# Memory work, query rotation and output banks in another order, and a fifth split-weight slot, in a hybrid encoder block on eight cores

## The chip, the cores and the metric

One Trainium2 chip, eight cores. Every core computes its own 256 of the 2048 tokens, with 64 tokens more ahead of them for the attention window, and reads all weights itself; the cores exchange nothing. The metric is the device time of the slowest core in microseconds (us).

## The reference

One layer of a hybrid block, all in float32. Three branches share one projection of the normed input, are gated and merged, and a squared-ReLU feed-forward part follows:

```python
h = rms_norm(x, attn_norm_g)
q_a, k_a, v_a, z_b, q_m = jnp.split(h @ w_in, IN_SPLITS, axis=-1)
o_a = swa_sink_attention(rope(q_a, positions), rope(k_a, positions), v_a, sinks)   # chunks of 64, window 128
o_b = spatial_gating(jax.nn.gelu(z_b), ln_g, ln_b, w_s, b_s)
k_m, v_m = jnp.split(rms_norm(mem, mem_norm_g) @ w_mem_kv, 2, axis=-1)             # 256 memory tokens
o_m = memory_cross_attention(q_m, k_m, v_m)
gates = jax.nn.sigmoid(h @ w_gate + b_gate)                                        # 3 x 1024
merged = sum over the three of gates * (o @ its rows of w_branch)
x = x + merged @ w_out
x = x + jnp.square(jax.nn.relu(rms_norm(x) @ w_ff1)) @ w_ff2
return rms_norm(x, final_norm_g)
```

D_MODEL is 1024, the feed-forward width 4096.

## The kernel before

**Precision.** A float32 product is made of three products in a reduced format (fp32r): each operand is split into a high part and a low part, and high x high, high x low and low x high are summed (lines 231 to 233).

**Strips.** The weights come as 120 strips of 128 x 1024 numbers, the first four with the input x. From strip 4 on, a strip goes through one pipeline: SyncE loads it into one of four tiles RAW (line 195) once VectorE is done with the strip four before it; ScalarE writes the high part W_hi (split_hi, line 560) once TensorE is done with the strip that held the slot; VectorE writes the low part W_lo = RAW - W_hi (split_lo, line 805); TensorE multiplies. There are four slots of W_hi and W_lo, so ScalarE is at most four strips ahead of TensorE, and VectorE three (LO_AHEAD).

**Stages.** Strips 0 to 11 are the projection (4: last queries, 5: values, 6 to 9: the gating input z, 10 and 11: memory queries). Strips 12 to 15 multiply the memory M (12 and 13 the values, line 268, each with one half of M; 14 and 15 the keys). Strips 16 to 39 are the 24 gates. Strips 40 to 47 are the branch products, 48 to 55 the output projection (line 463, two high products in one matmul of 512 columns, and line 464), 56 on the feed-forward part.

**Order.** Nothing schedules this kernel: each engine runs a list written out by hand, and semaphores hold the lists together. In the gates there is a slot for each gate g. TensorE multiplies the gate's strip, ahead of it at fixed gates comes a piece of attention (swa_scores line 348, swa_turn, swa_pv, and likewise for the memory). VectorE takes the gate's product out of PSUM (evict, line 863), does at fixed g a piece of something else, and splits strip 16 + g + LO_AHEAD. ScalarE first splits strip 16 + g + W_SLOTS, then makes the gate's tanh (line 658), then pieces of attention. The products of two gates lie in two PSUM banks in turn; VectorE may take out gate g once the tanh of gate g - 2 is made.

**Memory.** ScalarE scales the eight parts of mem into the high part of M (mem_hi, line 569), VectorE makes the low parts (mem_low, line 816), and TensorE needs the parts one after another. The sum of squares of mem is folded by VectorE in three steps (mem_fold, line 847), turned into a per-token sum by two matmuls (token_stat, line 285, ahead of gate 1), scaled by ScalarE, raised to -1/2 by GpSimd (line 1240), spread by two transposes (line 274, ahead of gate 3) and copied by ScalarE to mem_rstd_bc (line 728).

**Rotation.** ScalarE makes the sine and cosine of the angles (lines 631 to 634), VectorE scales them (scale_angles, lines 888 and 889), turns the keys (turn_keys, lines 894 to 897) and the queries in three steps of 1024 columns (turn_queries, lines 903, 905 and 908). Line 908 releases swa_scores(0), ahead of gate 2.

**Merging.** In the branch stage VectorE multiplies three branch products by their gates (terms, line 1131), GpSimd sums the three (lines 1270 and 1272; VectorE for the last), ScalarE makes the high part and VectorE the low part of merged (lines 747 and 1136). The output projection runs its first two strips together, the last two of eight products of each at the end, and each later strip waits until the sum of the strip two before it is taken out (lines 755 and 1161), as there are two banks.

Of the kernel before, what the change touches and what calls it, by code (L numbers as in the profile page):

```python
# [23 lines left out]
P = 128  # L24
# [31 lines left out]
RAW_SLOTS, W_SLOTS = 4, 4  # L56
WARM = 7
LO_AHEAD = W_SLOTS - 1
# [25 lines left out]
def build(nc, xw, memT, early, weights, small, gfin, yT):  # L84
    ctx = ExitStack()
    with ctx:
# [24 lines left out]
        ang, turns, COS, SIN = (sb(n, [P, TH]) for n in ("ang", "turns", "COS", "SIN"))  # L111
        x_rows, x_rstd_bc = sb("x_rows", [P, 3 * P]), sb("x_rstd_bc", [P, TH])
        mem_rows, mem_rstd_bc = sb("mem_rows", [P, MEM]), sb("mem_rstd_bc", [P, MEM])
# [5 lines left out]
        probsT, ff_rows = sb("probsT", [P, 1024]), sb("ff_rows", [P, 4 * T])  # L119
# [53 lines left out]
        def place(h):  # L173
            return 2 * (h % 2) + h // 2

# [50 lines left out]
        def _(pe):  # L226
# [183 lines left out]
            for g in range(GATES):  # L410
# [142 lines left out]
        def _(act):  # L553
            def split_hi(s):
# [4 lines left out]
                act.wait_ge(sig["strip_done"], s - W_SLOTS + 1)  # L559
# [72 lines left out]
            act.activation(turns[:], ang[:], ACT.Abs).then_inc(sig["trig"], 1)  # L632
            act.wait_ge(sig["trig"], 2)
            act.activation(COS[:], turns[:], ACT.Sin, bias=col(C_HALFPI), scale=-1.0).then_inc(sig["trig"], 1)
            split_hi(13)
            for k in range(4, KC):
                mem_hi(k)
# [8 lines left out]
            for s in range(16, 20):  # L646
                split_hi(s)
# [65 lines left out]
            for g in range(GATES):  # L713
# [9 lines left out]
                if g == 0:  # L723
                    act.wait_ge(sig["mem_stat"], 1)
                    mean_square(bank(4, MT), ST_MEM_MS, MT, sig["mem_ms"])
                if g == 2:
                    act.wait_ge(sig["mem_spread"], 1)
                    act.activation(mem_rstd_bc[:], bank(4, MEM), ACT.Copy).then_inc(sig["mem_rstd_ready"], 1)
# [21 lines left out]
            for m in range(OUT):  # L750
# [4 lines left out]
                act.activation(low_side[m % 2], bank(m % 2, T, T), ACT.Copy).then_inc(sig["out_low"], 1)  # L755
# [43 lines left out]
        def _(dve):  # L799
# [69 lines left out]
            def angles(part):  # L869
                if part == 0:  # L870
# [3 lines left out]
                    dve.tensor_scalar(turns[:], ang[:], 1.0 / 6.283185307179586, ROUND, ALU.mult, ALU.add)\  # L874
                        .then_inc(sig["angle_step"], 1)
                    dve.wait_ge(sig["angle_step"], 2)
                    dve.tensor_scalar(turns[:], turns[:], -ROUND, None, ALU.add).then_inc(sig["angle_step"], 1)
                for j in (2 * part, 2 * part + 1):
                    dve.wait_ge(sig["angle_step"], 3 + j)
                    dve.scalar_tensor_tensor(ang[:], turns[:], -TWO_PI_PARTS[j], ang[:], ALU.mult, ALU.add)\  # L880
# [55 lines left out]
            for s in range(U_S, MEM0):  # L936
# [139 lines left out]
            for g in range(GATES):  # L1076
# [12 lines left out]
                if g < 2:  # L1089
                    turn_queries(g + 1)  # L1090
                if g == 1:
# [265 lines left out]
```

## Time and profile before

The median of three runs is 382.72 us. The profiled execution took 382.73 us, and its slowest core shows a span of 380.9 us from the first to the last instruction.

| | before |
|---|---|
| median of the runs | 382.72 us |
| profiled execution | 382.73 us |
| span of the slowest core (core 5) | 380.9 us |
| spans of the eight cores | 377.5 to 380.9 us |
| TensorE busy | 368.0 us (97%) |
| VectorE busy | 269.9 us (71%) |
| ScalarE busy | 212.2 us (56%) |
| GpSimd busy | 24.9 us (7%) |
| DMA engines, mean busy share by 16 engines, weights queue | 56.5% |
| chain that ended last | TensorE 80%, DMA 5%, VectorE 5%, issue 3%, ScalarE 3%, GpSimd 3% |

PE is TensorE, DVE VectorE, ACT ScalarE, POOL GpSimd, SP SyncE. A number behind an L is a line of the kernel. Ends of matmuls are modelled, so their starts say more than their ends.

### The profile page before, as it was taken

To read this page: it belongs to the slowest core of one execution; us is meant where nothing else is said; L and a number is where in the kernel's file an instruction comes from. 1 tells how busy PE (TensorE), PEld (TensorE's weight loads), DVE (VectorE), ACT (ScalarE), POOL (GpSimd) and SP (SyncE) were. 2 spreads that over 40 slices of the span, in tenths; PEclk is the share of its full clock that TensorE was granted. 3 is DMA by queue.
4 is the path that set the end of the run, shared out by engine and by line. 5 is a ranking of instruction groups with operands and counts; after the bars stand their busy time and mean duration, and the time that the engine had idled before them with its cause. 6 is when DMAs were issued, how large, how long until landed. Compare 5 with 4: busy or idle time off the path is not lost.

```text
span 380.9 us, 6069 instructions; the slowest of 8 cores (377.5 to 380.9 us)
## 1 busy us (share of the span) xinstructions
PE 368.0 (97%) x2369; PEld 330.2 (87%) x2369; DVE 269.9 (71%) x407; ACT 212.2 (56%) x366; POOL 24.9 (7%) x37
## 2 busy tenths in 40 slices
PE   7999988999999999999999999999999999999992
PEld 6999988999989999997888888888888888888882
DVE  2885698589877675899988765488545874388653
ACT  4872885476647754343657863465435653365531
POOL 0050000000200000652000000000000000000000
PEclk9999999899999999999999999999999999999998
DMA  7999766354535555445585566455763557535502
GB/s 192 308 260 272 249 180 182 123 194 126 163 110 165 167 158 162 131 158 167 178 261 175 202 226 195 148 184 200 227 210 119 190 195 237 206 122 205 172 2 110
DMA packets 19500, 68.85 MB, mean 181 GB/s; under 512 B 2256, under 2 KB 2384, under 8 KB 19472
## 3 DMA queue, kind: packets, MB, share of 16 engines
q1 hardware_dynamic: 19008, 67.51, 56.5%
q0 software_dynamic: 320, 0.69, 0.7%
q8 instruction: 19, 0.31, 0.3%
q10 hardware_dynamic: 144, 0.26, 0.2%
q14 instruction: 9, 0.07, 0.1%
HBM read 66.72 MB, written 1.05 MB: 178 GB/s over the span
## 4 chain that ended last, share of the span: by engine, by line
PE 80%; DMA 5%; DVE 5%; issue 3%; ACT 3%; POOL 3%; POOLq 0%; SPq 0%; ACTq 0%; DVEq 0%
PE PS L463 19%; PE PS L464 9%; PE PS L231 8%; PE PS L534 7%; PE PS L532 7%; PE PS L533 7%; PE PS L232 7%; PE PS L233 7%; DMA RAW<-weights 3%; DMA XW<-xw 2%; POOL z_raw L1272 1%; PE PS L274 1%; DVE W_lo L805 1%; POOL z_raw L1270 1%; ACT W_hi L560 1%
## 5 line engine op out<-in xcount | busy, mean ns | idle before, releaser
L805 DVE TENSOR_TENSOR W_lo<-RAW,W_hi 128x1024 fp32r<-128x1024 f32 x116 | 144.7, 1248 | 38.1 <-ACT W_hi L560 37.8
L560 ACT ACTIVATE W_hi<-RAW 128x1024 fp32r<-128x1024 f32 x116 | 122.4, 1057 | 85.0 <-PE PS L534 42.9
L463 PE MATMUL PS<-H,W_hi 128*128 128x512 f32 x256 | 90.5, 398 | 0.0
L464 PE MATMUL PS<-H,W_lo 128*128 128x256 f32 x256 | 71.9, 281 | 0.0
L231 PE MATMUL PS<-H,W_hi 128*128 128x256 f32 (+1 forms) x240 | 70.5, 294 | 0.0
L232 PE MATMUL PS<-H,W_hi 128*128 128x256 f32 (+1 forms) x240 | 68.6, 286 | 0.0
L233 PE MATMUL PS<-H,W_lo 128*128 128x256 f32 (+1 forms) x240 | 68.5, 285 | 0.0
L463 PEld LDWEIGHTS PS<-H,W_hi 128*128 128x128 f32 x256 | 48.1, 188 | 11.8
L231 PEld LDWEIGHTS PS<-H,W_hi 128*128 128x128 f32 x240 | 46.5, 194 | 3.0 <-issue 2.6
L464 PEld LDWEIGHTS PS<-H,W_lo 128*128 128x128 f32 x256 | 48.4, 189 | 0.1
L232 PEld LDWEIGHTS PS<-H,W_hi 128*128 128x128 f32 x240 | 46.5, 194 | 0.0
L233 PEld LDWEIGHTS PS<-H,W_lo 128*128 128x128 f32 x240 | 46.5, 194 | 0.0
L1178 DVE TENSOR_TENSOR XW<-PS,XW 128x256 f32<-128x256 f32 x32 | 13.6, 424 | 24.8 <-ACT XW L767 24.8
L767 ACT ACTIVATE XW<-PS 128x256 f32<-128x256 f32 x32 | 12.3, 384 | 31.5 <-PE PS L464 31.4
L533 PE MATMUL PS<-W_lo,M 128*128 128x512 f32 x64 | 24.9, 389 | 0.0
L533 PE MATMUL PS<-W_lo,O_hi 128*128 128x512 f32 x64 | 24.9, 389 | 0.0
L532 PE MATMUL PS<-W_hi,O_hi 128*128 128x512 f32 x64 | 24.9, 389 | 0.0
L534 PE MATMUL PS<-W_hi,M 128*128 128x512 f32 x64 | 24.9, 389 | 0.0
L532 PE MATMUL PS<-W_hi,M 128*128 128x512 f32 x64 | 24.9, 389 | 0.0
L534 PE MATMUL PS<-W_hi,O_lo 128*128 128x512 f32 x64 | 24.9, 389 | 0.0
L463 PE MATMUL PS<-M,W_hi 128*128 128x512 f32 x64 | 23.1, 403 | 0.6 <-DVE W_lo L805 0.4
L1240 POOL TENSOR_TENSOR st<-st,mh 128x1 f32<-128x1 f32 (+2 forms) x6 | 5.1, 852 | 239.3 <-DVE st L1217 201.5
(188 smaller groups left out, 610.2 us busy)
## 6 DMA issues: line engine op xcount, KB each, us to landing
RAW<-weights SPq DMA_DIRECT2D x116, 512.0 KB, 4.4
XW<-xw SPq DMA_DIRECT2D x7, 416.0 KB, 9.1
mem_x<-memT SPq DMA_DIRECT2D x2, 512.0 KB, 10.9
yT<-G SPq DMA_DIRECT2D x3, 256.0 KB, 2.4
C<-small SPq DMA_DIRECT2D x1, 640.0 KB, 4.5
XW<-XW POOLq DMA_DIRECT2D x4, 128.0 KB, 9.7
mem_x<-gfin SPq DMA_DIRECT2D x1, 512.0 KB, 7.6
XW<-xw SPq DMA_DIRECT2D x1, 448.0 KB, 3.5
```

The source lines that it names most:

```text
L231: pe.matmul(out, wh, hi, start=start, stop=False, skip_group_check=shared)
L232: pe.matmul(out, wh, lo, start=False, stop=False, skip_group_check=shared)
L233: return pe.matmul(out, wl, hi, start=False, stop=stop, skip_group_check=shared)
L463: pe.matmul(out, wh, src[:, k, :, :].rearrange("p v t -> p (v t)"), start=start, stop=False)
L464: return pe.matmul(out[:, 0:T], wl, src[:, k, 0, :], start=False, stop=stop)
L532: pe.matmul(acc(half, t), hi[:, tokens], wh[:, cols], start=begin, stop=False)
L533: pe.matmul(acc(half, t), hi[:, tokens], wl[:, cols], start=False, stop=False)
L534: last = pe.matmul(acc(half, t), lo[:, tokens], wh[:, cols], start=False, stop=end)
L560: act.activation(W_hi[s % W_SLOTS][:], RAW[s % RAW_SLOTS][:], ACT.Copy).then_inc(sig["w_hi"], 1)
L767: act.activation(low_side[i % 2], bank((i + 2) % 3, T, T), ACT.Copy).then_inc(sig["low_side"], 1)
L805: dve.tensor_tensor(lo[:], raw, f32(hi[:]), ALU.subtract).then_inc(sig["w_lo"], 1)
L1178: dve.tensor_tensor(summed[i % 2], bank((i + 2) % 3, T), low_side[i % 2], ALU.add).then_inc(sig["ff1_evicted"], 1)
```

## The change

1. **Memory and rotation.** ScalarE makes the second half of M's high part right behind strip 12's split, and the sines behind strip 13's. VectorE makes the four low parts behind strip 13's split, scales the sines behind strip 15's, turns keys and the first two query steps in the next three slots, the third query step in gate slot 0, and folds the squares in gate slots 1 and 2. The memory statistic moves from gate 1 to gate 4 and from bank 4 to bank 7, the spread from gate 3 to gate 6, the rows, keys and values that follow to gate slots 4, 8 and 10. The first transposes no longer wait for mem_rstd_bc; the first weighted sum (ahead of gate 7) does.
2. **Fifth slot.** W_SLOTS is 5, ScalarE splits five strips ahead; VectorE stays three ahead up to gate 9, makes two splits there and is four ahead afterwards. Room is made by sharing tiles: ff_rows, x_rows and mem_rows lie in probsT, turns in KM.
3. **Output banks.** The output projection takes banks 0, 1 and 3 in turn; its third strip waits for the seventh of the combinations of line 1131, the later ones for the sum of the strip three before.

```diff
-RAW_SLOTS, W_SLOTS = 4, 4
+RAW_SLOTS, W_SLOTS = 4, 5
-LO_AHEAD = W_SLOTS - 1
+LO_AHEAD, FURTHER = 3, 9
...
-        probsT, ff_rows = sb("probsT", [P, 1024]), sb("ff_rows", [P, 4 * T])
+        probsT = sb("probsT", [P, 1024])
+        ff_rows, x_rows, mem_rows, turns = probsT, probsT[:, 0:3 * P], probsT[:, 512:512 + MEM], KM[:, 0:TH]
...
+        def out_bank(m, n=512, o=0):
+            return bank((0, 1, 3)[m % 3], n, o)
...
             def swa_turn(n):
                 pe.wait_ge(sig["p_ready"], (n + 1))
-                if n == 0:
-                    pe.wait_ge(sig["mem_rstd_ready"], 1)
...
                 if n == 0:
                     pe.wait_ge(sig["v_copied"], 1)
+                    pe.wait_ge(sig["mem_rstd_ready"], 1)
...
-                if g == 1:
+                if g == 4:
                     pe.wait_ge(sig["mem_sum"], 3)
-                    pe.wait_ge(sig["act_evicted"], 5)
-                    token_stat(mem_sq, bank(4), (0, P), sig["mem_stat"])
-                if g == 3:
+                    token_stat(mem_sq, bank(7), (0, P), sig["mem_stat"])
+                if g == 6:
                     pe.wait_ge(sig["mem_rows_ready"], 1)
                     pe.wait_ge(sig["mem_ms"], 1)
-                    spread(mem_rows, bank(4), (0, P), sig["mem_spread"])
+                    spread(mem_rows, bank(7), (0, P), sig["mem_spread"])
...
             for m in range(2, OUT):
-                pe.wait_ge(sig["out_summed"], m - 1)
-                strip_by_side(OUT0 + m, bank(m % 2), merged)
+                if m == 2:
+                    pe.wait_ge(sig["term_ready"], BRANCH - 1)
+                else:
+                    pe.wait_ge(sig["out_summed"], m - 2)
+                strip_by_side(OUT0 + m, out_bank(m), merged)
...
-                act.wait_ge(sig["strip_done"], s - W_SLOTS + 1)
+                if s >= W_SLOTS:
+                    act.wait_ge(sig["strip_done"], s - W_SLOTS + 1)
...
             split_hi(12)
+            for k in range(4, KC):
+                mem_hi(k)
+            split_hi(13)
             act.wait_ge(sig["angle"], 1)
...
-            split_hi(13)
-            for k in range(4, KC):
-                mem_hi(k)
             split_hi(14)
...
-            for s in range(16, 20):
+            for s in range(16, GATE0 + W_SLOTS):
                 split_hi(s)
...
                 if s == QM_S:
-                    scale_angles()
-                if s in (QM_S, QM_S + 1):
-                    for k in range(4 + 2 * (s - QM_S), 6 + 2 * (s - QM_S)):
+                    for k in range(4, KC):
                         mem_low(k)
             for j in range(MEM_STRIPS):
                 split_lo(MEM0 + j + LO_AHEAD)
                 if j == 0:
-                    mem_fold(0)
+                    scale_angles()
                 if j == 1:
-                    mem_fold(1)
-                    mem_fold(2)
-                if j == 2:
                     turn_keys()
-                if j == 3:
-                    turn_queries(0)
+                if j >= 2:
+                    turn_queries(j - 2)
...
-                if g < 2:
-                    turn_queries(g + 1)
+                if g == 0:
+                    turn_queries(2)
                 if g == 1:
+                    mem_fold(0)
+                if g == 2:
+                    mem_fold(1)
+                    mem_fold(2)
+                if g == 4:
                     rows_of(mem_rows, ST_MEM_RSTD, MT, sig["mem_rstd"], sig["mem_rows_ready"])
-                if g == 6:
+                if g == 8:
                     evict_keys()
-                if g == 8:
+                if g == 10:
                     evict_values()
...
-                split_lo(GATE0 + g + LO_AHEAD)
+                if g == FURTHER:
+                    split_lo(GATE0 + g + LO_AHEAD)
+                split_lo(GATE0 + g + LO_AHEAD + (1 if g >= FURTHER else 0))
```

The later splits of VectorE all become `split_lo(... + LO_AHEAD + 1)`, and the output stage's reads of its banks `out_bank(m, ...)`.

VectorE, in the memory strips, before; the W_lo rows are the splits of strips 13 to 15, the M rows the low parts of the memory's second half:

```order
L805 TENSOR_TENSOR W_lo1<-RAW1,W_hi1 128x1024
L888 TENSOR_TENSOR SIN<-SIN,x_rstd_bc 128x320
L889 TENSOR_TENSOR COS<-COS,x_rstd_bc 128x320
L816 SCALAR_TENSOR_TENSOR M<-mem_x,XW,M 128x256 x2
L805 TENSOR_TENSOR W_lo2<-RAW2,W_hi2 128x1024
L816 SCALAR_TENSOR_TENSOR M<-mem_x,XW,M 128x256 x2
L805 TENSOR_TENSOR W_lo3<-RAW3,W_hi3 128x1024
```

The same place in the change:

```order
L810 TENSOR_TENSOR W_lo3<-RAW1,W_hi3 128x1024
L821 SCALAR_TENSOR_TENSOR M<-mem_x,XW,M 128x256 x4
L810 TENSOR_TENSOR W_lo4<-RAW2,W_hi4 128x1024
L810 TENSOR_TENSOR W_lo0<-RAW3,W_hi0 128x1024
L893 TENSOR_TENSOR SIN<-SIN,x_rstd_bc 128x320
L894 TENSOR_TENSOR COS<-COS,x_rstd_bc 128x320
```

The four low parts of M stand together behind strip 13's split, and the sines behind strip 15's.

ScalarE at the same place, before; W_hi rows are the splits of strips 12 to 14, M rows the high parts of M:

```order
L560 ACTIVATE W_hi0<-RAW0 128x1024
L631 ACT_TABLE_LOAD
L631 ACTIVATE SIN<-ang,XW 128x320
L632 ACTIVATE turns<-ang 128x320
L634 ACTIVATE COS<-turns,XW 128x320
L560 ACTIVATE W_hi1<-RAW1 128x1024
L569 ACTIVATE M<-mem_x,XW 128x256 x4
L560 ACTIVATE W_hi2<-RAW2 128x1024
```

In the change:

```order
L565 ACTIVATE W_hi2<-RAW0 128x1024
L574 ACTIVATE M<-mem_x,XW 128x256 x4
L565 ACTIVATE W_hi3<-RAW1 128x1024
L639 ACT_TABLE_LOAD
L639 ACTIVATE SIN<-ang,XW 128x320
L640 ACTIVATE KM<-ang 128x320
L642 ACTIVATE COS<-KM,XW 128x320
L565 ACTIVATE W_hi4<-RAW2 128x1024
```

The second half of M and strip 13 have moved ahead of the table load and the sines; strip 14's split ends the piece in both.

VectorE from the split of strip 17 to that of strip 20, before (k rows are the key turn, the 4x256 rows on XW the query steps, PS rows evictions of gates 0 and 1):

```order
L805 TENSOR_TENSOR W_lo1<-RAW1,W_hi1 128x1024
L894 TENSOR_TENSOR k_rot<-k_rot,SIN 128x320
L895 TENSOR_TENSOR k_raw<-k_raw,COS 128x320
L897 TENSOR_TENSOR k_rot<-k_rot,k_raw 128x320
L805 TENSOR_TENSOR W_lo2<-RAW2,W_hi2 128x1024
L903 TENSOR_TENSOR XW<-XW,SIN 128x4x256
L863 TENSOR_TENSOR XW<-PS,x_rstd_bc 128x256
L905 TENSOR_TENSOR XW<-XW,COS 128x4x256
L805 TENSOR_TENSOR W_lo3<-RAW3,W_hi3 128x1024
L863 TENSOR_TENSOR XW<-PS,x_rstd_bc 128x256
L908 TENSOR_TENSOR XW<-XW 128x4x4x64
L810 COPY mem_rows<-st 128x256
```

In the change, from the split of strip 17 as well:

```order
L810 TENSOR_TENSOR W_lo2<-RAW1,W_hi2 128x1024
L908 TENSOR_TENSOR XW<-XW,SIN 128x4x256
L810 TENSOR_TENSOR W_lo3<-RAW2,W_hi3 128x1024
L910 TENSOR_TENSOR XW<-XW,COS 128x4x256
L868 TENSOR_TENSOR XW<-PS,x_rstd_bc 128x256
L913 TENSOR_TENSOR XW<-XW 128x4x4x64
L810 TENSOR_TENSOR W_lo4<-RAW3,W_hi4 128x1024
L868 TENSOR_TENSOR XW<-PS,x_rstd_bc 128x256
L852 TENSOR_TENSOR G<-G 128x1024
```

The last query step stands behind one eviction instead of two and ahead of strip 19's split, the keys are turned ahead of strip 17's split, and the first fold (G) comes behind gate 1's eviction.

## Rows read from the trace of the kernel before

**Rows 1.** Span and mean granted TensorE clock of two cores.

```profile
core 5: 380.9 us, clock 0.992
core 7: 379.7 us, clock 0.996
```

**Rows 2.** Waits of TensorE, core 5: who <- whom: us in total, times, longest.

```profile
PE PS L348 <- DVE XW L908: 1.7, 1, 1.7
PE PS L299 <- DVE W_lo L828: 1.4, 1, 1.4
PE PS L268 <- DVE M L816: 1.4, 2, 1.2
...
PE PS L463 <- DVE W_lo L805: 0.4, 1, 0.4
PE PS L463 <- DVE G L1161: 0.2, 1, 0.2
```

**Rows 3.** Waits of TensorE on core 7.

```profile
PE PS L268 <- DVE M L816: 0.9, 2, 0.7
```

**Rows 4.** Windows, core 5 then 7: us; PE, PEld, DVE, ACT, POOL busy; clock; DMA.

```profile
67.34:70.74 3.40, 3.40 (x20) 3.18 (x19) 2.39 (x5) 1.07 (x7) 0.00 (x0) 0.50 0.41 135
...
67.34:70.74 3.40, 3.40 (x33) 3.28 (x30) 2.21 (x5) 1.25 (x7) 0.00 (x0) 1.00 0.49 153
```

**Rows 5.** Timeline of TensorE, core 5: start, us, what, [idle before <-releaser].

```profile
49.90 0.36 PE L268 MATMUL PS<-W_hi,M 128*128 128x256 f32 x1 [1.24 <-DVE M L816]
...
64.98 0.28 PE L232 MATMUL PS<-H,W_hi 128*128 128x256 f32 x1
65.10 0.28 PE L233 MATMUL PS<-H,W_lo 128*128 128x256 f32 x1
67.12 1.06 PE L348 MATMUL PS<-k_rot,XW 64*128 64x128 f32 x8 [1.74 <-DVE XW L908]
...
177.93 0.50 PE L463 MATMUL PS<-M,W_hi 128*128 128x512 f32 x1 [0.24 <-DVE G L1161]
```

**Rows 6.** Timeline of ScalarE in the memory strips.

```profile
43.52 1.28 ACT L631 ACT_TABLE_LOAD   x1
...
47.20 1.70 ACT L569 ACTIVATE M<-mem_x,XW 128x256 fp32r<-128x256 f32 x4
48.80 1.04 ACT L560 ACTIVATE W_hi<-RAW 128x1024 fp32r<-128x1024 f32 x1
```

**Rows 7.** Timeline of VectorE in the memory strips.

```profile
49.27 0.88 DVE L816 SCALAR_TENSOR_TENSOR M<-mem_x,XW,M 128x256 fp32r<-128x256 f32 x2
...
54.59 1.22 DVE L805 TENSOR_TENSOR W_lo<-RAW,W_hi 128x1024 fp32r<-128x1024 f32 x1
55.73 1.22 DVE L847 TENSOR_TENSOR G<-G 128x512 f32<-128x512 f32 x2
```

**Rows 8.** Chain that ended last, at the memory statistic: start, us, what.

```profile
62.06 0.34 PE PS L285 x4
```

**Rows 9.** Landing of the weight loads issued between 62 and 120 us.

```profile
DMA to landing us min/median/max: 3.2/4.0/4.9
```

**Rows 10.** Timeline of VectorE in the branch stage.

```profile
151.00 0.95 DVE L1131 SCALAR_TENSOR_TENSOR z_raw<-G,PS 128x768 f32<-128x768 f32 x1 [1.25 <-PE PS L233]
...
171.80 1.76 DVE L805 TENSOR_TENSOR W_lo<-RAW,W_hi 128x1024 fp32r<-128x1024 f32 x1
173.48 0.94 DVE L1131 SCALAR_TENSOR_TENSOR z_y<-G,PS 128x768 f32<-128x768 f32 x1
...
175.89 0.43 DVE L1136 SCALAR_TENSOR_TENSOR M<-z_y,M 128x256 fp32r<-128x256 f32 x1 [0.22 <-ACT M L747]
```

**Rows 11.** Splits of VectorE, 53:150, then 151:174: xcount: ns min/median/max, starts, forms.

```profile
L805 DVE TENSOR_TENSOR W_lo<-RAW,W_hi x28: 1193/1218/1226, 52.1 to 148.5; 128x1024 fp32r<-128x1024 f32 x28
...
L805 DVE TENSOR_TENSOR W_lo<-RAW,W_hi x7: 1220/1758/1760, 151.9 to 171.8; 128x1024 fp32r<-128x1024 f32 x7
```

**Rows 12.** Timeline of GpSimd in the branch stage.

```profile
171.62 0.86 POOL L1270 TENSOR_TENSOR z_raw<-z_raw 128x256 f32<-128x256 f32 x1 [2.02 <-DVE z_raw L1131]
```

More of the change, by code:

```diff
@@ L110, in build @@
         POS, ident = EARLY[:, 0:TH], EARLY[:, TH:TH + P].bitcast(F32)
-        ang, turns, COS, SIN = (sb(n, [P, TH]) for n in ("ang", "turns", "COS", "SIN"))
-        x_rows, x_rstd_bc = sb("x_rows", [P, 3 * P]), sb("x_rstd_bc", [P, TH])
-        mem_rows, mem_rstd_bc = sb("mem_rows", [P, MEM]), sb("mem_rstd_bc", [P, MEM])
+        ang, COS, SIN = (sb(n, [P, TH]) for n in ("ang", "COS", "SIN"))
+        x_rstd_bc, mem_rstd_bc = sb("x_rstd_bc", [P, TH]), sb("mem_rstd_bc", [P, MEM])
         k_raw, k_rot, v_raw = sb("k_raw", [P, TH]), sb("k_rot", [P, TH]), sb("v_raw", [P, TH])
@@ L629, in _ @@
             split_hi(12)
+            for k in range(4, KC):
+                mem_hi(k)
+            split_hi(13)
             act.wait_ge(sig["angle"], 1)
             act.activation(SIN[:], ang[:], ACT.Sin, scale=col(C_SIGN)).then_inc(sig["trig"], 1)
-            act.activation(turns[:], ang[:], ACT.Abs).then_inc(sig["trig"], 1)
+            act.activation(turns, ang[:], ACT.Abs).then_inc(sig["trig"], 1)
             act.wait_ge(sig["trig"], 2)
-            act.activation(COS[:], turns[:], ACT.Sin, bias=col(C_HALFPI), scale=-1.0).then_inc(sig["trig"], 1)
-            split_hi(13)
-            for k in range(4, KC):
-                mem_hi(k)
+            act.activation(COS[:], turns, ACT.Sin, bias=col(C_HALFPI), scale=-1.0).then_inc(sig["trig"], 1)
             split_hi(14)
@@ L722, in _ @@
                         swa_o(n)
-                if g == 0:
+                if g == 3:
                     act.wait_ge(sig["mem_stat"], 1)
-                    mean_square(bank(4, MT), ST_MEM_MS, MT, sig["mem_ms"])
-                if g == 2:
+                    mean_square(bank(7, MT), ST_MEM_MS, MT, sig["mem_ms"])
+                if g == 5:
                     act.wait_ge(sig["mem_spread"], 1)
-                    act.activation(mem_rstd_bc[:], bank(4, MEM), ACT.Copy).then_inc(sig["mem_rstd_ready"], 1)
+                    act.activation(mem_rstd_bc[:], bank(7, MEM), ACT.Copy).then_inc(sig["mem_rstd_ready"], 1)
                 if g == 3 + ATTEND:
@@ L754, in _ @@
                     act.wait_ge(sig["out_summed"], m - 1)
-                act.activation(low_side[m % 2], bank(m % 2, T, T), ACT.Copy).then_inc(sig["out_low"], 1)
+                act.activation(low_side[m % 2], out_bank(m, T, T), ACT.Copy).then_inc(sig["out_low"], 1)
                 act.wait_ge(sig["x1_ready"], m + 1)
@@ L873, in angles @@
                     dve.wait_ge(sig["angle_step"], 1)
-                    dve.tensor_scalar(turns[:], ang[:], 1.0 / 6.283185307179586, ROUND, ALU.mult, ALU.add)\
+                    dve.tensor_scalar(turns, ang[:], 1.0 / 6.283185307179586, ROUND, ALU.mult, ALU.add)\
                         .then_inc(sig["angle_step"], 1)
                     dve.wait_ge(sig["angle_step"], 2)
-                    dve.tensor_scalar(turns[:], turns[:], -ROUND, None, ALU.add).then_inc(sig["angle_step"], 1)
+                    dve.tensor_scalar(turns, turns, -ROUND, None, ALU.add).then_inc(sig["angle_step"], 1)
                 for j in (2 * part, 2 * part + 1):
                     dve.wait_ge(sig["angle_step"], 3 + j)
-                    dve.scalar_tensor_tensor(ang[:], turns[:], -TWO_PI_PARTS[j], ang[:], ALU.mult, ALU.add)\
+                    dve.scalar_tensor_tensor(ang[:], turns, -TWO_PI_PARTS[j], ang[:], ALU.mult, ALU.add)\
                         .then_inc(sig["angle_step"], 1)
@@ L1146, in _ @@
             terms(0)
-            split_lo(BRANCH0 + LO_AHEAD)
+            split_lo(BRANCH0 + LO_AHEAD + 1)
             for m in range(1, BRANCH - 1):
@@ L1160, in _ @@
                 dve.wait_ge(sig["out_low"], m + 1)
-                dve.tensor_tensor(x1[:, t], bank(m % 2, T), low_side[m % 2], ALU.add).then_inc(sig["out_summed"], 1)
+                dve.tensor_tensor(x1[:, t], out_bank(m, T), low_side[m % 2], ALU.add).then_inc(sig["out_summed"], 1)
                 dve.wait_ge(sig["out_summed"], m + 1)
```

12 lines of the change are left out of this document (6 added, 6 removed).

## Prediction, made before the changed kernel ran

> **What bounds the kernel now.** Read the spans first [rows 1]: the slowest core takes 380.9 us, core 7 takes 379.7 us. The profiled execution took 382.73 us, so 1.8 us lie outside the slowest span, and the median of the three runs (382.72) is the same time; every sum below starts from 382.73. TensorE works nearly without a pause, so only what makes it pause, or slows it, can be won. The list of its waits on core 5 is short [rows 2]: 1.7 us once before the first attention scores (L348, for VectorE's L908), 1.4 us in two waits in the memory strips (L268, for L816), and 0.4 and 0.2 us at the output projection (L463). Each comes once; none repeats from gate to gate. L299 waits at the very start, where no code changes. Core 7 waits only 0.9 us in the memory strips [rows 3], the rest alike.
>
> The clock is the other item [rows 4]. In the 3.4 us from 67.34, right behind the long wait, core 5 was granted 0.50, the lower level of 1.2 GHz; core 7 in the same stretch 1.00. Half speed for 3.4 us is 1.7 us. Core 5 is the slowest by its clock, not by more work: without it it would show 379.2 and core 7 would be last.
>
> What a wait costs is a little more than its idle time. At 64.98 and 65.10 two matmuls start 0.12 apart, the next one at 67.12 [rows 5]: 2.02 less 0.12 is 1.9 us for 1.74 idle, so a wait costs 0.16 above its idle time. A gate strip of 24 matmuls takes 24 x 0.12 = 2.9 us.
>
> **Memory strips.** TensorE was free for the second half of M at 49.90 - 1.24 = 48.66 [rows 5]. ScalarE's order there was: table load and sines from 43.52, the split of strip 13, M's second half from 47.20 (1.70 for four), the split of strip 14 at 48.80 [rows 6]. The change permutes just these: M's half from 43.5 to 45.2, strip 13 to 46.2 (1.05), sines, strip 14 at 48.8 as before. On VectorE strip 13's low part (1.22) then ends near 47.5, and the four low parts of M, 0.44 each (two took 0.88 [rows 7]), come from 48.0 to 49.3, one per 0.44 us, while TensorE uses one per 6 x 0.12 = 0.72. So both waits go. Next in line is strip 14: its high part ends at 49.9, its low part at 51.1, and TensorE wants it at 48.7 + 2.9 = 51.6; 0.5 us of cover. Gain on core 5: 1.4 idle plus 2 x 0.16, less some slack inside the strip, 1.5; on core 7 0.9 to 1.2, I take 1.0. Lower bound 0.5 if strip 14 or M is still late by that cover.
>
> **Scores.** In before VectorE did the last query step (L908) behind the eviction of gate 1 and TensorE, free at 67.12 - 1.74 = 65.38, stood still. In after that step stands in slot 0. TensorE comes sooner too: by 1.4 (above) and by the 0.34 of the L285 statistic, which moves from gate 1 to gate 4 [rows 8]: 63.6. VectorE from the split of strip 16 at 54.59: a 1024-wide operation starts the next 1.14 later (54.59 to 55.73 [rows 7]). Of these there remain six up to the end of the query step (strips 16, 17, 18 and three query steps), three 320-wide key operations at about 0.45 (the nearest rows: 256-wide at 0.44) and one eviction at 0.4: 54.6 + 6.84 + 1.35 + 0.4 = 63.2. So the queries are ready 0.4 us ahead of TensorE, where they were 1.74 late. The sum folds of memory, 2 x 1.14, that stood before are what makes the room. Gain 1.9 on every core; bounds 0 (everything given back to a late VectorE) and 1.9. I take 1.9 because the step no longer waits for an eviction that itself waits for TensorE. If the pause goes, the reason for the low clock goes with it: 1.7 more on core 5, nothing on core 7.
>
> The folds are not free where they land. They must be done before gate 4's statistic: VectorE from 63.2 has strip 19, eviction, fold, strip 20, the first softmax head (about 1.6, four operations of 0.4 by the nearest rows), eviction, folds: 4 x 1.14 + 0.8 + 1.6 = 70.2. TensorE arrives at 63.6 + 1.0 (scores, eight at 1.06 in all [rows 5]) + 2 x 2.9 = 70.4. Cover 0.2; bounds 0 to 0.5. The statistic (0.34) and its transpose are moved, not added. The copy of the memory norm on ScalarE now releases the first weighted sum (gate 7) rather than the first transpose; its slot also holds a split behind a load. Loads landed after 3.2 to 4.9 us [rows 9], so that wait costs between 0 and 4.9 - 3.2 = 1.7. For these three tight places together I take 0.2.
>
> **Fifth slot.** ScalarE may split a strip one slot sooner, VectorE still three ahead until gate 9, where it makes one extra split of 1.22, and four ahead afterwards. No instruction is added. The extra split delays one eviction by 1.22; a bank is wanted one whole strip (2.9) later, so it costs nothing, 1.2 if that cover were gone. Until gate 9 the raw tile is asked for no sooner but wanted one slot sooner, so ScalarE will now wait for loads, with the gate's tanh queued behind. A split of VectorE ends at worst 2.9 after eviction g-2; plus 4.0 landing, 1.06 split and 0.5 tanh is 8.5, and the eviction that needs this tanh comes four strips, 11.6, after g-2: 3 us spare. Cost 0. Its gain in the gates is 0 as well: no gate strip waits for weights. The buffers now shared (rows, turns) have lifetimes apart; 0.
>
> **Output projection.** VectorE paces the branch stage: its first combination starts at 151.00, its eighth at 173.48 [rows 10], 22.5 / 7 = 3.2 us each against TensorE's 2.9. The reason is in the splits: median 1758 ns here, 1218 in the gates [rows 11], and here GpSimd adds at the same time (0.86 from 171.62 [rows 12], across the split at 171.80).
> The last low part of merged ends at 175.89 + 0.43 = 176.3 however the slots are counted. So the 0.4 us wait for strip 49's low part (171.80 + 1.76 = 173.6) goes, but TensorE then stands at the seventh and eighth product instead and reaches the same 176.37. Only the next wait is won: strip 50 has its own bank and its weights early, so the 0.24 before 177.93 [rows 5] goes, 0.4 with the restart. Bounds: 0 and all three, 0.4 + 0.2 + 3 x 0.16 = 1.1. I take 0.4.
> The Trainium skill (SBUF — State Buffer, Who interferes with whom) says that a VectorE instruction with two SBUF inputs contends with a GpSimd instruction that reads SBUF. By that rule the splits stay long, since the change leaves GpSimd's adds where they are, and the gain is the 0.4; were the splits 1.2 long, VectorE's slot would be 2.7, TensorE the pacer, and the gain nearer 1.1. The trace agrees with the rule, 1758 against 1218 ns.
>
> **Sum.** Core 5: 380.9 - 1.5 - 1.9 - 1.7 - 0.4 = 375.4. Core 7: 379.7 - 1.0 - 1.9 - 0.4 = 376.4, now the slowest. 376.4 + 1.8 + 0.2 = 378.4 us, 4.3 below before (1.1%).
>
> **Rivals.** (a) The scores still wait. For it: VectorE is only 0.4 ahead by my count, and 1.9 us of work misplaced on it brings the whole wait back. Against: two 1.14 folds are out of its way. 378.4 + 1.9 = 380.3. (b) One new wait in gates 4 to 7 (fold, load of the norm's slot) of about 0.8: 379.2. For it the cover of 0.2. (c) The output stage gives all of 1.1: 377.7. For it, strips split sooner everywhere; against it the 3.2 us pace. (d) Slower: the load chain of the fifth slot. If landings in gates 0 to 8 took 8.0 instead of 4.0, the 3 us spare is gone and each of nine gates loses 1: 387.4. It decides against the change from 7.5 us on (nine times 0.5 is the gain); the longest landing there was 4.9. (e) The edit does nothing: the waits are TensorE's own, with nothing else late behind them, so this needs every gain to be given back: 382.7.
>
> **Numbers.** Forecast 0.60, (a) 0.13, (b) 0.12, (c) 0.07, (d) 0.04, (e) 0.04. The range of the forecast is 377.6 to 379.1; from (c) with an easier start of the slowest core, 377.3, to (a), 380.4, it holds 0.85 or so. What this kernel's measurement can tell from no change is put at 2%, 7.7 us: to be faster than 375.1 the waits would have to be worth twice what they show, 0.03; slower than 390.4 is only (d) at its worst, 0.02; within 0.95.
>
> **What would show it.** In the profile after: no wait of the memory strips' matmuls for M; no or under 0.3 us before the scores; granted clock 1.00 on all cores between 60 and 75; strip 14 not waiting for its low part; no wait of TensorE at the statistic of gate 4 or the first weighted sum; splits of ScalarE waiting for loads in gates 0 to 8, without a wait of TensorE; a longer wait for merged at the pair and none before its successor. I am wrong if another core's start decides the slowest span, or if a pause elsewhere brings the low clock back.

## The result, and the profile after

The changed kernel takes 380.17 us, median of 5 runs (lowest 378.99); before, measured beside it, 383.74 (lowest 382.55). (Two of the five runs, at 393 us, had two cores of one die at a clock of 0.92 and are left out of the ratio, as such runs are throughout.) The other three took 378.99, 379.44 and 380.17 us, so 379.44 is the time to hold against the forecast, and 380.17 is the longest of the three. The ratio of the comparable runs is 0.990, 95% interval 0.986 to 0.994: 1.0% faster, clear of the noise, and inside the 2% that the prediction called no change to this measurement. Forecast were 378.4 us and a ratio to the median shown of 378.4 / 382.72 = 0.989. The profiled execution took 378.99 us, its slowest core 377.2 us, with 1.8 us outside the span as before. Beside [rows 1], spans and clocks after, of three of the eight cores:

```profile
core 4: 377.2 us, clock 0.998
core 5: 375.8 us, clock 0.998
...
core 7: 376.0 us, clock 0.997
```

Core 5 gained 5.1 us (380.9 to 375.8) where the prediction's sum gave 5.5, core 7 3.7 (379.7 to 376.0) where it gave 3.3. But the slowest is neither: it is core 4, which stood at 377.5 before and gained almost nothing. Its waits of TensorE tell why; they answer to [rows 2] (who <- whom: us in total, times, longest):

```profile
PE PS L367 <- ACT mem_rstd_bc L733: 1.1, 1, 1.1
...
PE PS L277 <- DVE mem_x L1015: 0.8, 1, 0.8
PE PS L464 <- DVE M L1143: 0.4, 1, 0.4
```

Line numbers have moved: L367 is the weighted sum of the attention (mem_rstd_bc is ScalarE's copy of the memory norm), L277 the transposes of the softmax weights of the memory attention (which lie in the tile mem_x by then), L464 the output projection. The old waits for M, for the queries (L908) and for W_lo at L463 are gone. In their place stand two that were not there, 1.10 + 0.78 = 1.9 us of idle time: about as much as the scores' wait of 1.74 that went. (Core 4 had no wait in the memory strips before, and so nothing to win there.) Over all cores, L367 waits on cores 3, 4, 5 and 0 (1.06, 1.10, 0.39, 0.17; for the last the profile names no releaser), L277 on five cores (0.50, 0.05, 0.19, 0.78, 0.15 on cores 0, 1, 3, 4, 5), none of either on 2, 6 and 7.

The start of the gates is as forecast. TensorE around the scores, core 4 (start, us, what), where [rows 5] had [1.74 <-DVE XW L908]:

```profile
62.22 0.28 PE L236 MATMUL PS<-H,W_lo 128*128 128x256 f32 x1
62.43 0.72 PE L351 MATMUL PS<-k_rot,XW 64*128 64x128 f32 x8
```

No idle time; on cores 0 and 7 it is 0.11. The granted clock stayed up behind them. Window of core 4, columns as in [rows 4]:

```profile
64.00:68.00 4.00, 4.00 (x36) 4.00 (x35) 3.90 (x8) 2.88 (x9) 0.00 (x0) 1.00 0.64 187
```

No core fell to the lower level between 56 and 92 us. Now the first new wait, read back along the chain that ended last on core 4 (start us, us, what):

```profile
68.93 1.15 DVE W_lo L810
...
70.09 5.50 DMA RAW<-weights
...
75.62 1.06 ACT W_hi L565
...
76.98 0.58 ACT probsT L687
77.56 1.40 ACT mem_x L670 x8
...
79.05 0.82 ACT W_hi L565
79.87 0.52 ACT G L663
80.39 0.28 ACT mem_rstd_bc L733
...
80.92 0.65 PE PS L367 x4
```

VectorE's split frees a raw tile at 70.09, the load of strip 25 into it takes 5.50 us, and ScalarE's split of that strip stands first in its slot. ScalarE, core 4 (start, us, what, [idle before <-releaser]):

```profile
75.62 1.06 ACT L565 ACTIVATE W_hi<-RAW 128x1024 fp32r<-128x1024 f32 x1 [3.21 <-DMA RAW<-weights]
```

3.21 us in which ScalarE could have made a tanh, the copy of the transposed softmax weights (probsT) and the exponentials of the next scores (mem_x), and made none of them. They come after, in one run almost without a gap (76.6 to 80.7), and the copy of the norm is the last. TensorE, core 4, was ready at 80.92 - 1.10 = 79.82:

```profile
80.92 0.65 PE L367 MATMUL PS<-probsT,v_tok 128*64 128x256 f32 x4 [1.10 <-ACT mem_rstd_bc L733]
```

ScalarE's waits for weight loads on core 4 over the whole span, and below in another fence those of core 5 before:

```profile
ACT W_hi L565 <- DMA RAW<-weights: 26.2, 13, 6.4
```

```profile
ACT W_hi L560 <- DMA RAW<-weights: 10.2, 5, 5.8
```

13 waits of 26.2 us instead of 5 of 10.2. (Core 4 itself had 7 of 8.6 us before.) The new ones lie in the gates: between 64 and 115 us ScalarE waited for no load on any core before, and in the change 4 to 9 times on every core, 5.9 to 11.6 us in all. The prediction expected ScalarE to wait for loads and put the price at nothing. The reason for the waits is countable. Strip s's raw tile is free once VectorE has split strip s - 4; three ahead, that is in the slot of strip s - 7. Before, ScalarE wanted strip s in the slot of strip s - 4, three slots or 8.7 us later; with five slots it wants it in that of strip s - 5, two slots or 5.8 us later. From this the time up to VectorE's split, the last work in its slot, is taken. In the chain above 2.3 us were left: the load was issued at 70.09, and ScalarE stood ready at 75.62 - 3.21 = 72.41. The median landing of 4.0 us [rows 9] does not fit into that, and 5.5 us less so.

The second new wait is the same at one remove. The chain on core 4:

```profile
98.83 4.95 DMA RAW<-weights
...
103.80 1.06 ACT W_hi L565
```

Behind this split come the tanh and the attention output's high part (L694) on ScalarE, then on VectorE its low part (L1033), the layer norm of the gating branch and the next split and eviction, then the memory's softmax, hardly with a pause. It ends on VectorE:

```profile
117.17 0.43 DVE L1033 TENSOR_TENSOR O_lo<-PS,O_hi 128x256 fp32r<-128x256 f32 x1 [2.39 <-ACT O_hi L694]
...
117.71 1.22 DVE L1015 TENSOR_TENSOR mem_x<-mem_x,st 128x1024 f32<-128x1024 f32 x1
```

and TensorE comes behind it:

```profile
118.99 1.09 PE L277 MATMUL PS<-EARLY,mem_x 128*128 128x128 f32 x8 [0.78 <-DVE mem_x L1015]
```

L277 needs the softmax weights normalised in L1015, and VectorE makes them only behind the low part of the attention's output (L1033), for whose high part (L694) it stood 2.39 us. That pause is not new in itself. On core 4 before it was 0.55 us shorter, and TensorE did not wait behind it:

```profile
117.03 0.42 DVE L1033 TENSOR_TENSOR O_lo<-PS,O_hi 128x256 fp32r<-128x256 f32 x1 [1.84 <-ACT O_hi L689]
```

At the output, VectorE and TensorE of core 4:

```profile
172.04 0.42 DVE L1143 SCALAR_TENSOR_TENSOR M<-z_raw,M 128x256 fp32r<-128x256 f32 x1
```

```profile
172.51 0.50 PE L464 MATMUL PS<-M,W_hi 128*128 128x512 f32 x1 [0.38 <-DVE M L1143]
```

Every core waits once, 0.35 to 0.38, for merged (M) where it waited 0.35 to 0.38 for W_lo, and nowhere for the sum of the pair before (0.24).

### The profile page after: what moved, and what is told of

Its sections match the earlier page's. It is cut to its first block, busy times and chain, and to the rows that moved or that the text cites. A ratio compares the mean times of both kernels' runs of the same rounds, so it can differ in the third digit from the quotient of the medians.

```text
span 377.2 us, 6067 instructions; the slowest of 8 cores (374.7 to 377.2 us)
## 1 busy us (share of the span) xinstructions
PE 367.2 (97%) x2369; PEld 329.3 (87%) x2369; DVE 269.1 (71%) x407; ACT 211.4 (56%) x366; POOL 27.0 (7%) x37
## 4 chain that ended last, share of the span: by engine, by line
PE 60%; DMA 11%; DVE 11%; ACT 8%; issue 5%; POOL 2%; SPq 2%; POOLq 0%; DVEq 0%; ACTq 0%
PE PS L464 19%; DMA RAW<-weights 11%; PE PS L465 10%; PE PS L537 7%; PE PS L536 7%; PE PS L538 7%; ACT W_hi L565 3%; DVE W_lo L810 3%; PE PS L234 2%; PE PS L235 2%; PE PS L236 2%; PE PS L277 1%; POOL z_raw L1279 1%; SPq L204 1%; DVE z_raw L1138 1%
## 5 line engine op out<-in xcount | busy, mean ns | idle before, releaser
L464 PE MATMUL PS<-H,W_hi 128*128 128x512 f32 x256 | 90.5, 398 | 0.0
L234 PE MATMUL PS<-H,W_hi 128*128 128x256 f32 (+1 forms) x240 | 70.0, 292 | 0.0
L464 PEld LDWEIGHTS PS<-H,W_hi 128*128 128x128 f32 x256 | 48.1, 188 | 11.7
L234 PEld LDWEIGHTS PS<-H,W_hi 128*128 128x128 f32 x240 | 45.9, 191 | 3.2 <-issue 1.9
L1247 POOL TENSOR_TENSOR st<-st,mh 128x1 f32<-128x1 f32 (+2 forms) x6 | 6.6, 1099 | 246.9 <-DVE st L1224 200.9
L464 PE MATMUL PS<-M,W_hi 128*128 128x512 f32 x64 | 22.9, 402 | 0.4 <-DVE M L1143 0.4
```

Of the source, the lines that this page charges most:

```text
L234: pe.matmul(out, wh, hi, start=start, stop=False, skip_group_check=shared)
L464: pe.matmul(out, wh, src[:, k, :, :].rearrange("p v t -> p (v t)"), start=start, stop=False)
```

## The experiments

Theory: the order gave the whole gain and the fifth slot takes some of it back, since a split at the head of ScalarE's slot stands at a load and holds the attention pieces behind it. Rivals: the new waits come from the order (the norm's copy releases the first weighted sum, folds sit on VectorE), or they are the chance of one execution.

**Without the fifth slot, and the change again beside it.**

```
-RAW_SLOTS, W_SLOTS = 4, 5
+RAW_SLOTS, W_SLOTS = 4, 4
...
-                if g == FURTHER:
-                    split_lo(GATE0 + g + LO_AHEAD)
-                split_lo(GATE0 + g + LO_AHEAD + (1 if g >= FURTHER else 0))
+                split_lo(GATE0 + g + LO_AHEAD)
```

and `LO_AHEAD + 1` to `LO_AHEAD` in the later stages.

> The change without its fifth slot: four slots, VectorE three ahead throughout; order and banks as changed. Theory (loads): the two waits of TensorE that are new after the change, 1.1 us before the first weighted sum (for the norm's copy on ScalarE) and 0.8 us before the memory transposes, come from ScalarE's splits being wanted before their loads have landed. Without the fifth slot both are gone, ScalarE waits for loads only in the start, and the slowest span is 375.5 to 376.2 instead of 377.2; time about 377.8. Rival (order): they come from the memory steps being put later and from the release moved to the weighted sum; then both stay and the span stays near 377. On the output projection 0.4 to 0.6 us: TensorE waits for strip 49's low part again, but less for merged, no net change.

> The changed kernel itself on the same chip, to compare with the version without the fifth slot. Theory (loads): 377 us spans on the slowest core, about 1.3 us more than without the fifth slot; rival (order): the same within 0.3 us.

378.81 us without it (median, ratio to before 0.988, 0.986 to 0.989), 380.51 us with it (0.992, 0.990 to 0.994) on the same chip: intervals apart, 1.7 us. (The first measurement of the change, at a ratio of 0.990, puts the difference nearer 1 us.) Without the slot TensorE waits on no core at L367 or L277, and ScalarE waits for no load on any core between 64 and 115 us. TensorE's waits on core 5, the slowest at 376.9 us, where 375.5 to 376.2 was expected:

```profile
...
PE PS L234 <- DVE W_lo L810: 0.5, 2, 0.3
PE PS L271 <- DVE M L821: 0.5, 1, 0.5
PE PS L464 <- DVE W_lo L810: 0.4, 1, 0.4
...
```

The two waits at L234 came at 20.66 and 43.45 us, ahead of the memory strips. The shared tiles are still in this version, so it is not they that make TensorE wait.

In this second profiled execution of the change the wait at L367 was on seven cores and longer; core 0, at 380.2 us where about 377 was expected:

```profile
PE PS L367 <- ACT mem_rstd_bc L733: 2.1, 1, 2.1
...
```

and the clock fell right behind it (window of the same core):

```profile
84.00:87.60 3.60, 3.60 (x20) 3.60 (x19) 1.56 (x2) 1.57 (x3) 0.00 (x0) 0.53 0.09 35
```

The load that led to this wait took 6.16 us:

```profile
74.90 6.16 DMA RAW<-weights
```

So the waits are no chance of one execution, only their size is. On the slowest core they ran from 1.9 us of idle time to 2.1 and a stretch at half speed on top.

**The fifth slot alone, on the kernel before.** The slots, the buffers shared for them and the extra split, nothing of the order.

```
-RAW_SLOTS, W_SLOTS = 4, 4
+RAW_SLOTS, W_SLOTS = 4, 5
...
-LO_AHEAD = W_SLOTS - 1
+LO_AHEAD, FURTHER = 3, 9
```

> The kernel before with the fifth slot alone (and the shared tiles that make its room); order and banks as before. Theory: no gain anywhere, since no gate strip waits for weights; ScalarE waits for loads in gates 0 to 10 as after the change (about 10 us more of it), the waits of 1.4, 1.7 and 0.2 us stay, slowest span 380.5 to 381.5. A wait before the memory transposes of up to 0.8 us appears if the loads cause it. Rival (the slot is what helps): the spans fall by over 1 us.

385.65 us, one run, against a median of 383.82 and a highest of 385.18 for before on that chip. Core 5 was the slowest, with 383.8 us where 380.5 to 381.5 was expected:

```profile
...
PE PS L349 <- DVE XW L910: 1.7, 1, 1.7
...
PE PS L275 <- DVE mem_x L1017: 0.4, 1, 0.4
PE PS L464 <- DVE M L1140: 0.4, 1, 0.4
...
```

The waits for M and for the queries stay. At the output the wait of 0.4 for W_lo has become one for merged on every core, and the 0.24 for the sum stays, so the change of name there is the slot's doing and wins nothing. New is the wait at L275 (L277 in the change) on four cores, 0.27 to 0.80, so that one needs no new order; cores 5 and 7 also wait for evictions (L865) between 103 and 116 us, 0.18 to 0.57 each. The wait for the norm's copy did not come: TensorE still loses 1.74 at the scores ahead of it. ScalarE waits for loads between 64 and 115 us on every core, 5.9 to 12.6 us. How much of the 1.8 us above before is the slot's stays open, since four cores (1, 2, 4, 5) had a stretch at the lower clock too, where two had it in [rows 4]'s execution.

**The order alone, and the banks alone.** The first is the version without the fifth slot with the output projection's two banks put back; the second is before with the three banks.

```
-            return bank((0, 1, 3)[m % 3], n, o)
+            return bank(m % 2, n, o)
...
-                if m == 2:
-                    pe.wait_ge(sig["term_ready"], BRANCH - 1)
-                else:
-                    pe.wait_ge(sig["out_summed"], m - 2)
+                pe.wait_ge(sig["out_summed"], m - 1)
```

> The memory and rotation order alone, with four slots and two output banks. Theory: it carries nearly the whole gain: the waits in the memory strips and before the scores are gone (at most 0.5 and 0.1 left), no new ones; at the output projection 0.4 for strip 49's low part and 0.24 for the sum taken out stay; slowest span 376.3 to 377.3, 0.4 above the version with three banks on equal cores.

> The kernel before with the three output banks alone. Forecast's step: the wait of 0.24 us before 177.93 (for the sum taken out) goes and everything else stays, 0.4 us less in all; the 0.4 us for strip 49's low part stays, as does the seventh and eighth product's short wait for merged. Rival: another wait (for strip 50's low part, which VectorE ends at 177.4) takes its place and nothing is gained.

378.82 us and 382.55 us, one comparable run each (before: medians 382.82 and 383.82 beside them). The order alone has the time of the version with order and banks. TensorE, core 1, order alone:

```profile
PE PS L464 <- DVE W_lo L807: 0.4, 1, 0.4
PE PS L464 <- DVE G L1163: 0.2, 1, 0.2
```

Both output waits of before are back, on every core. With the banks alone the 0.24 is gone on every core and the 0.4 stays. The banks win the second output wait and nothing else, 0.24 us and the 0.16 of a restart, too little for these times to show.

**ScalarE's split at the end of its slot.** Still five slots; only the place of the possibly waiting instruction is changed, up to gate 12.

```
-                split_hi(GATE0 + g + W_SLOTS)
+                if g >= LATE:
+                    split_hi(GATE0 + g + W_SLOTS)
...
+                if g < LATE:
+                    split_hi(GATE0 + g + W_SLOTS)
```

> The changed kernel, with ScalarE's split for the strip five ahead at the end of its gate slot instead of at the start, in gates 0 to 12; all else and the fifth slot as changed. Theory (ScalarE stands at a load with the slot's work queued behind): the wait of up to 2.1 us before the first weighted sum and the one of up to 0.8 us before the memory transposes both go or fall under 0.2 us, ScalarE still waits for some loads, and the slowest span is near 376.5, as without the fifth slot (376.9). Rival (the two waits need the loads themselves to come later or the sharing of the SBUF tiles): they stay.

378.63 us (ratio 0.9885, 0.986 to 0.991). ScalarE's waits for loads on core 5, the slowest here, then TensorE's waits:

```profile
ACT W_hi L565 <- DMA RAW<-weights: 15.5, 8, 5.4
```

```profile
...
PE PS L271 <- DVE M L824: 0.5, 1, 0.5
PE PS L464 <- DVE M L1146: 0.4, 1, 0.4
```

Nearly all of the 15.5 us lies ahead of the gates. Between 64 and 115 us no core waits more than 0.9 us for loads, where the change waited 5.9 to 11.6: the split now comes behind its gate's tanh, for whose eviction ScalarE waits instead (11 to 12 us on every core), and by then the load has landed. No core waits at L367, and none at L277 for the softmax weights of the memory. That settles the mechanism: not the fifth slot, not the shared buffers, both of which are still here, but a split that ScalarE asks for too early and that stands ahead of the attention pieces. Whether a long wait at the end of the slot would be harmless it does not show, as hardly any was left. The rival of the expectation, that the loads or the sharing make the waits wherever the split stands, is out.

It also shows the slot's best case: 378.63 with it, against 378.81 without, no difference to be seen. With the order alone (378.82) these are the fastest versions found. As the interval of the change's second measurement (0.990 to 0.994) touches this one, it is the waits in the traces that tell the two apart; the time agrees.

**A later issue of another load.** The constants of the later stages (640 KB) are loaded in the queue of the weights ahead of strip 26; could they be what makes the strip late?

```
-                if s == 26:
+                if s == 30:
```

> The changed kernel with the one load of small constants (640 KB) issued ahead of strip 30's weights instead of ahead of strip 26's. In the traces of the change this load stands between the loads of strips 25 and 26, which then land after 3.5 to 6.2 us, just where ScalarE waits in gate slots 4 and 5. Theory (a queue of loads makes the wait before the first weighted sum): that wait falls from up to 2.1 us to under 0.5 us on every core, the one before the memory transposes (0.8 us at most) stays on some cores, slowest span about 376.5 to 377. Rival (every load is late there, the constants or not): waits of 1 us and more remain before the first weighted sum on some cores.

379.31 us, one run. The wait at L367 went on all cores (ScalarE's longest wait for a load between 64 and 80 us is 1.4 to 2.0 on seven of them, 3.0 on core 6; in the change it was 1.4 to 3.2), and another came at about 110 us, on cores 3, 4, 5 and 7 (1.45, 0.57, 0.17, 0.85):

```profile
PE PS L234 <- DVE XW L868: 1.5, 1, 1.5
...
PE PS L277 <- DVE mem_x L1015: 0.8, 1, 0.8
```

Its chain on core 3:

```profile
97.25 6.53 DMA RAW<-weights
...
103.80 0.73 ACT W_hi L565
```

followed by the tanh, the high part of the output, and the layer norm on VectorE, behind which the eviction is late. So the constants are probably a part of why just that strip was late, as far as one run can tell, but moving them moved the wait. This load, of strip 33, is issued behind gate 9's extra split and by the count has three slots again; yet ScalarE stood ready for it at 103.80 - 2.38 = 101.42, 4.2 us after its issue. So the third slot that VectorE's extra split gives back does not cover a load of 6.5 us either.

**The query step back in gate 1.**

```
-                if g == 0:
-                    turn_queries(2)
...
+                    turn_queries(2)
```

(the added line now stands in the branch for `g == 1`).

> The changed kernel with the third query step back in gate slot 1 of VectorE (ahead of the first fold). Forecast's step: the step's place behind gate 1's eviction makes the wait, so TensorE waits 1.7 us before the first scores again on every core, 1.9 us in all, and later the folds make it wait at the statistic of gate 4 for about 0.3 to 0.5. If the idle is what brings the clock down, some of the eight cores, not all, show 0.50 for 3.4 us behind it near 65 us and are 1.7 us longer. Rival (the folds' removal made the room): a wait under 1 us.

381.33 us, one run. All eight cores wait again, 1.74 us to the digit; core 2:

```profile
PE PS L351 <- DVE XW L913: 1.7, 1, 1.7
...
```

Why always 1.74 shows in the chain of the kernel before, core 5, where TensorE was free at 65.38 and started the scores at 67.12:

```profile
65.41 0.42 DVE XW L863
...
65.84 1.14 DVE XW L908
```

The eviction of gate 1 can start only when TensorE has ended that gate, and the query step comes behind it: the wait is the length of these two, 0.42 and 1.14 us, and of the hand-overs, however early VectorE was. So the folds' removal could not have won it without this move. Whether the move would have won it with the folds left in place was not tried.

No core waits at L367 here, though ScalarE waits for loads between 64 and 115 us as in the change (3.7 to 12.5 us): TensorE comes 1.9 us later. So that wait takes both parts, the fifth slot and the time that the new order wins ahead of it. The clock fell on two of the eight. Windows of core 2, then of core 0:

```profile
66.00:69.40 3.40, 3.40 (x19) 3.40 (x18) 2.35 (x5) 2.25 (x9) 0.00 (x0) 0.54 0.43 147
```

```profile
66.00:69.40 3.40, 3.40 (x31) 3.40 (x29) 3.03 (x7) 1.45 (x9) 0.00 (x0) 1.00 0.46 154
```

The three cores with longest spans here are 2 (379.5), 6 (378.5), both with the dip, and 1 (378.1). The further wait at gate 4's statistic that I expected did not come, on any core: I missed there, and the cover of 0.2 for the folds was better than it looked.

**GpSimd's adds thinned out.** The two adds of the branch stage over 1 column instead of 256, all else as in the change; 255 columns of each sum are left out.

> The changed kernel with GpSimd's two sums of the branch products made over 1 column instead of 256 (255 columns of the sum are left out; same instructions, waits and order). Theory (shared port): VectorE's splits in the branch stage fall from 1.76 to 1.22 us, VectorE's period from 3.2 to 2.9 us (TensorE's), the first piece's wait for merged (0.35 to 0.38 us on every core) goes and the span is 0.5 to 0.7 us shorter at the output projection. Rival (ScalarE's late copies or VectorE's own combinations pace the stage): splits at 1.22 or not, the wait for merged stays.

The splits of VectorE between 147 and 172 us (line, xcount: ns min/median/max, first and last start, forms), here (core 2) and in the change (core 4):

```profile
L810 DVE TENSOR_TENSOR W_lo<-RAW,W_hi x9: 1216/1219/1220, 146.2 to 171.5; 128x1024 fp32r<-128x1024 f32 x9
```

```profile
L810 DVE TENSOR_TENSOR W_lo<-RAW,W_hi x7: 1220/1758/1764, 148.6 to 168.6; 128x1024 fp32r<-128x1024 f32 x7
```

VectorE's combinations of core 2 then come every 2.88 us (163.07, 165.95) and wait about 0.45 us each for TensorE, and the wait for merged is gone on every core. The time (379.27 us, one run) says little: core 2 had the 0.8 at L277 again, and the 0.5 to 0.7 us expected of the span cannot be read from it. What the trace shows is the cause of the one wait left at the output, by its length worth 0.38 + 0.16, about 0.5 us.

## Why the prediction was right, and where it missed

- **Memory strips: right.** No wait for M on seven cores, 0.20 on core 7; forecast was none. Single cores of the change's second execution and of other versions show up to 0.52, so the order does not remove the wait for every start. Strip 14's cover of 0.5 held.
- **Scores: right, in cause and size.** 1.74 to between 0 and 0.11 on every core. The count had the queries 0.4 ahead of TensorE; 0.11 late on two cores is an error of half a microsecond in a sum of ten operations. The experiment with the query step put back shows that without this move nothing is won. The prediction gave two reasons, the room made by the folds and a step that no longer waits for gate 1's eviction. The constant 1.74 shows the second; whether the first was needed as well is open.
- **Clock: right.** Core 5 was at 1.00 after the scores; of the 5.1 us that it gained, 1.7 are the dip's. That the dip goes with the pause is shown by the step put back, where it came again, on two other cores: the four traces with the pause of 1.74 have such a dip on 2, 2, 2 and 4 cores, the seven without it on none between 60 and 76 us. But I asked only about the pause that went: a new pause can bring it as well, and did in the change's second execution.
- **Output projection: right.** The wait changes its name from W_lo to merged (by the fifth slot) and the next one goes (by the banks), 0.4. GpSimd's adds as the reason for VectorE's pace were argued from [rows 11] and [rows 12]; now it is shown by the adds thinned out. By the rule of the Trainium skill (SBUF — State Buffer, Who interferes with whom) the splits had to stay long where GpSimd adds and be short where it hardly does; the trace agrees, 1758 and 1219 ns.
- **Folds and statistic: right as to the folds.** No wait at gate 4's statistic on any core.
- **Fifth slot: wrong, the step that failed.** "3 us spare. Cost 0" measured 1.7 us between medians on one chip, nearer 1 us by the first measurement. Two things were wrong in that term. The spare time was counted for the tanh and the eviction alone; the attention pieces that stand behind the tanh in the same ScalarE slot (the exponentials of the next scores, 1.4 in all, the output's high part, the norm's copy) have their own takers, and those had less than the waits for loads took. And the landing put in was the median of 4.0 with a longest of 4.9, from one core and one stretch [rows 9]; the loads on the chains of the late strips took 4.95 to 6.53 on other cores.
- **The three tight places: the right place, the size too small.** The prediction saw that the norm's copy now releases the first weighted sum behind a split that waits for a load, and bounded it by 0 to 1.7. It took 0.2 for all three. Measured were 1.10, 1.06, 0.39, 0.17 and four times nothing in one execution, and up to 2.06 in the other, beyond the bound too: the bound was the spread of the landings, not the time for which ScalarE can stand. I ought to have priced the slowest of eight cores and not a typical one: the end is set by whichever core draws the late load.

How the sum came out near all the same: the forecast of 378.4 is a price of the order and the banks alone, which measured 378.81 with the slot left out (a ratio of 0.988 to before, where the forecast's was 0.989). The change itself lies above it, at 379.44 in the first measurement (380.17 as the median of all five runs) and 380.51 in the second. None of the three is within the forecast's own 377.6 to 379.1; the first two are within the wider 377.3 to 380.4, the last just outside it. So the nearness is in part luck: a gain counted rightly, less a price that was put at nothing and is small beside 380 us. Nor did the core of the sum decide the end: it was core 4, neither 5 nor 7, and by its new waits, not by its start. Of the signs that the prediction named, no wait of TensorE at the first weighted sum, and splits waiting for loads without a wait of TensorE, failed. Rival (b), one new wait of about 0.8 in gates 4 to 7, is what happened, by its second cause, the load, and larger on the slowest core; with 0.12 it had too little weight. The wait at 118 was in none of the cases. (a), (c) and (e) did not happen; that 380.17 lies close to (a)'s 380.3 is chance, as the scores did not wait. (d) has the load chain as its cause but wanted landings of 7.5 us; they took up to 6.5.

What stays open: why the loads of single strips take up to 6.5 us. The constants' load probably has a part, as the wait that moved suggests; the rest was not tried. Nor was a fifth raw tile, which would give the load its third slot back; whether there is room for it in SBUF is open too.

## What to carry to other kernels

Deepening a rotation moves the producer's request forward, but not the transfer that feeds it. Compute the slots between the transfer's issue and its first taker before and after: here three became two, of which 2.3 us were left in one measured case, for loads of 4.0 us and up to 6.5. If it no longer fits, put the instruction that needs the transfer at the end of its engine's slot, where it is asked for later and nothing of the slot stands behind it, or leave the rotation alone.

For an edit costed at nothing, list every instruction queued behind the one that may wait and find the margin of each one's taker; the tightest decides, not the obvious chain. And take a landing time as the longest over all cores, since the slowest of eight is what is measured.

## What was not expected of the hardware

- A single pause of TensorE of 1.74 us was followed by about 3.4 us at the lower of the two clock levels on some cores and not on others: 3 and 5 in the kernel before, 3 and 7 with the banks alone, 2 and 6 with the query step put back, 1, 2, 4 and 5 with the fifth slot alone, 10 of 32. The pause was the same on all eight each time. So a wait can cost twice its length (1.74 and 1.7 us), and which core pays cannot be told from the program. The pauses of up to 1.52 us at L367 were followed by none, the one of 2.06 by one.
- VectorE's 256-wide low part of merged doubles as well beside GpSimd's adds. In the change, then with the adds thinned out, on VectorE:

```profile
164.89 0.89 DVE L1143 SCALAR_TENSOR_TENSOR M<-z_raw,M 128x256 fp32r<-128x256 f32 x1 [0.22 <-ACT M L752]
```

```profile
163.94 0.42 DVE L1143 SCALAR_TENSOR_TENSOR M<-z_raw,M 128x256 fp32r<-128x256 f32 x1
```
